# Inverting the delta rule's 16 by 16 diagonal blocks on VectorE instead of by three doubling levels

**Profiler page.** One profiled execution on the slowest core, in us unless ns is written; L12 is line 12 of the kernel. 1 busy time (PEld: TensorE's weight loads), 2 busy tenths in 40 slices (PEclk: granted clock), 3 DMA queues, 4 the chain that ended last, 5 costly groups with the idle time before them and its releaser, 6 DMA issues.

```text
span 355.8 us, 4960 instructions; the slowest of 8 cores (353.1 to 355.8 us)
## 1 busy us (share of the span) xinstructions
PE 329.7 (93%) x2070; PEld 202.7 (57%) x2070; DVE 164.9 (46%) x338; ACT 111.7 (31%) x204; POOL 39.2 (11%) x30
## 2 busy tenths in 40 slices
PE   8989999999999999898999998999998999998663
PEld 7658776665667666686798923436862433342110
DVE  0739999976744768687888250200220200020003
ACT  2624437465544007571443300134103200031000
POOL 0105322223221403120010000000000000000000
PEclk9999999999999999999999999999999999999998
DMA  7999654667397696985448699999999999999980
GB/s 154 360 350 338 216 187 135 221 162 233 117 286 267 174 284 174 293 290 188 168 127 288 210 295 340 351 341 340 337 337 345 350 323 337 324 354 343 341 286 31
DMA packets 14358, 94.24 MB, mean 265 GB/s; under 512 B 1600, under 2 KB 2112, under 8 KB 4224
## 3 DMA queue, kind: packets, MB, share of 16 engines
q1 hardware_dynamic: 13680, 90.00, 77.0%
q0 software_dynamic: 656, 3.93, 3.4%
HBM read 93.66 MB, written 0.26 MB: 264 GB/s over the span
## 4 chain that ended last, share of the span: by engine, by line
PE 72%; DMA 12%; DVE 10%; ACT 3%; issue 1%; POOL 1%; SPq 0%; DVEq 0%; ACTq 0%
PE banks L502 14%; DMA slot<-ffn_down 9%; PE banks L949 8%; PE banks L473 7%; PE banks L475 7%; PE banks L474 7%; DMA xraw<-xT 3%; PE banks L954 3%; PE banks L901 2%; PE banks L885 2%; PE banks L931 2%; PE banks L759 2%; DVE Xinv L1521 1%; PE banks L542 1%; PE banks L771 1%
## 5 line engine op out<-in xcount | busy, mean ns | idle before, releaser
L473 PE MATMUL banks<-xh,wlo 128*128 128x512 f32 x112 | 44.8, 400 | 1.7 <-ACT pads L1000 1.1
L475 PE MATMUL banks<-xh,whi 128*128 128x512 f32 x112 | 43.7, 390 | 0.0
L474 PE MATMUL banks<-xl,whi 128*128 128x512 f32 x112 | 43.7, 390 | 0.0
L426 POOL TENSOR_TENSOR wlo<-slot,whi 128x1024 fp32r<-128x1024 f32 x11 | 27.5, 2499 | 72.2 <-ACT whi L991 72.2
L969 PE MATMUL banks<-slot,hT 128*64 128x512 f32 x88 | 21.0, 602 | 8.6 <-DMA slot<-ffn_down 8.6
L949 PE MATMUL banks<-slot,xnT 128*64 128x512 f32 x128 | 28.9, 593 | 0.1
L1582 DVE BATCH_NORM_STATS2 small<-banks 128x6 f32<-128x512 f32 x3 | 2.1, 700 | 53.5 <-PE banks L969 31.1
L1280 DVE SCALAR_TENSOR_TENSOR kvT<-pads,cst,kvT 128x512 f32<-128x512 f32 x24 | 26.0, 1084 | 0.9
L473 PEld LDWEIGHTS banks<-xh,wlo 128*128 128x128 f32 x112 | 21.0, 188 | 9.0 <-issue 3.0
L475 PEld LDWEIGHTS banks<-xh,whi 128*128 128x128 f32 x112 | 21.0, 188 | 4.6
L474 PEld LDWEIGHTS banks<-xl,whi 128*128 128x128 f32 x112 | 21.1, 188 | 4.1
(11 more groups left out here) (319 smaller groups left out, 541.8 us busy)
## 6 DMA issues: line engine op xcount, KB each, us to landing
slot<-stream SPq DMA_DIRECT2D x48, 1024.0 KB, 11.5
slot<-ffn_main SPq DMA_DIRECT2D x16, 1024.0 KB, 20.7
slot<-ffn_down SPq DMA_DIRECT2D x11, 1024.0 KB, 32.1
slot<-ffn_rest SPq DMA_DIRECT2D x8, 768.0 KB, 21.2
cst<-table SPq DMA_DIRECT2D x1, 1097.0 KB, 16.2
slot<-stream SPq DMA_DIRECT2D x2, 512.0 KB, 7.6
xraw<-xT SPq DMA_DIRECT2D x2, 512.0 KB, 9.7
mT<-memT POOLq DMA_DIRECT2D x1, 1024.0 KB, 6.0
```

Source lines behind the costliest of these rows:

```text
L426: pool.tensor_tensor(wlo[:, n % 2, :], slots[at][:, (n % 2) * KD * P:(n % 2 + 1) * KD * P], whi[:, n % 2, :].bitcast(F32), ALU.subtract).t ...
L473: mm(ps, lo[:, c], xh[:, k, :], start=k == 0, stop=False)
L474: mm(ps, hi[:, c], xl[:, k, :], start=False, stop=False)
L475: last = mm(ps, hi[:, c], xh[:, k, :], start=False, stop=k == KD - 1)
```

**Starting point.**

| what | value |
|---|---|
| median of 3 runs | 358.29 us (357.90 to 359.03) |
| profiled execution, its own time | 357.47 us |
| its span on the slowest core (core 6) | 355.8 us |
| spans of the eight cores | 353.1 to 355.8 us |
| TensorE matmul busy | 329.7 us, 93% |
| VectorE busy | 164.9 us, 46% |
| ScalarE busy | 111.7 us, 31% |
| GpSimd busy | 39.2 us, 11% |
| moved from and to HBM | 93.9 MB, 264 GB/s over the span |

**Task.**

```python
decay = jnp.exp(jnp.where(incl, gc[..., :, None] - gc[..., None, :], -jnp.inf))
k_beta = k * beta[..., None]
a_mat = jnp.where(strict, jnp.einsum('bhnid,bhnjd->bhnij', k_beta, k) * decay, 0.0)
t_inv = lax.linalg.triangular_solve(eye + a_mat, jnp.broadcast_to(eye, a_mat.shape),
                                    left_side=True, lower=True, unit_diagonal=True)
u = jnp.einsum('bhnij,bhnjd->bhnid', t_inv, v * beta[..., None])
w = jnp.einsum('bhnij,bhnjd->bhnid', t_inv, k_beta * jnp.exp(gc)[..., None])
```

**Patch.** The 2 by 2 start and the levels 1, 2 and 3 of doubling are gone from TensorE and ScalarE. `inverse_of_blocks` on VectorE takes their place. The 16 matrices have 8 diagonal blocks of 16 by 16 each, 128 blocks, one to a partition. Four copies gather the blocks of `A2T` on the partitions' quarters in `diag`, a 32 by 32 block transpose brings each block's entries to one partition, and the inverse is made there by doubling with element products and sums along the free axis. The way back is the same in reverse, into `Xinv`, which GpSimd has set to zero. TensorE, ScalarE and VectorE then do the levels 4, 5 and 6 as before; the half products of level 4 and 5 now go to bank 5 and stand ahead of the odd transposes, and the side work is set between the stages anew. Value transposes and their copies move ahead of the compressed blocks' products. GpSimd cuts the decay ahead of the last low part, and gathers `A2Todd` twice instead of five times. The constant table is 508 columns shorter, and `gl`, `blk` have other places.

```diff
 C_IDENT, C_UPPER, C_ONES, C_PAIR, C_LEVEL = 0, P, 2 * P, 3 * P, 4 * P
-C_MASK = C_LEVEL + P + 5 * P
+C_MASK = C_LEVEL + 2 * P
...
+BLK = 16
+LEVELS = (4, 5, 6)
...
+        diag = reg("diag", [P, 512], XT + 16)
+        diag_t = reg("diag_t", [P, 512], XT + 18)
+        blkA = reg("blkA", [P, BLK * BLK], 7)
+        blkX = reg("blkX", [P, BLK * BLK], 8)
...
+            pool.wait_ge(w_lo, 3)
+            for n in range(3, N_WIN - 1):
+                w_low(n)
+
             for h in range(H):
                 pool.wait_ge(dexp_done, h + 1)
                 pool.affine_select(out=decay[:, h, :], in_=decay[:, h, :], compare_op=ALU.is_ge, fill=0.0,
                                    base=0, pattern=[[0, R], [1, P]], channel_multiplier=-1).then_inc(dmask_done, 1)
+            w_low(N_WIN - 1)
+            pool.wait_ge(gcb_ps, H)
+            pool.memset(Xinv[:, :, :], 0.0).then_inc(x_zero, 1)
             pool.wait_ge(win_ps, N_WIN)
             pool.dma_start(xown[:, :], x_own).then_inc(xown_loaded, 16)
-            for l in range(1, LV - 1):
-                pool.wait_ge(a2_done, H)
-                if l > 2:
-                    pool.wait_ge(z_ps, H * (l - 2))
+            pool.wait_ge(a2_done, H)
+            for l in (4, 5):
                 pool.tensor_copy(A2Todd[:, l % 2, :, :, :].rearrange("p h c (q b) -> p (h c q) b", b=1 << l),
                                  odd(A2T.rearrange("p h s -> p (h s)"), l)).then_inc(a2_odd, 1)
...
+            def inverse_of_blocks():
...
+                dve.wait_ge(a2_done, H)
+                for a in range(4):
+                    ch.do(dve.tensor_copy(diag[quarter(a), :].rearrange("p (i u b) -> p u b i", u=4 * R, b=2),
+                                          a_units[quarter(a), :, quarter(a)].rearrange("p u (b i) -> p u b i", b=2)))
+                ch.wait()
+                ch.link(dve.transpose(diag_t[:, :], diag[:, :]))
...
+                for b in (2, 4, 8):
+                    tmp = diag[:, 0:b * b * b].rearrange("p (r c k) -> p r c k", c=b, k=b)
+                    z = blkZ[:, 0:b * b].rearrange("p (r c) -> p r c", c=b)
+                    for q in range(BLK // (2 * b)):
...
+                        ch.link(dve.tensor_tensor(tmp, rows(a3, top), columns(x3[:, top, top]), ALU.mult))
+                        ch.link(dve.tensor_reduce(z, tmp, AX_X, ALU.add))
+                        ch.link(dve.tensor_tensor(tmp, rows(x3, low), columns(z), ALU.mult))
+                        ch.link(dve.tensor_reduce(x3[:, low, top], tmp, AX_X, ALU.add))
...
+                ch.link(dve.transpose(diag[:, :], diag_t[:, :]))
+                dve.wait_ge(x_zero, 1)
+                for a in range(4):
+                    last = dve.tensor_copy(x_units[quarter(a), :, quarter(a)].rearrange("p u (b k) -> p u b k", b=2),
+                                           diag[quarter(a), :].rearrange("p (k u b) -> p u b k", u=4 * R, b=2))
+                    if a < 3:
+                        ch.do(last)
+                last.then_inc(blk_inv, 1)
...
+            dve.wait_ge(rope_done, 1)
+            rope_keys(0)
+            dve.wait_ge(win_ps, N_WIN)
+            dve.wait_ge(blk_inv, 1)
+            for h in range(H):
+                x_odd_copy(4, h)
+            rope_keys(1)
```

More of the change, by code:

```diff
@@ new lines, in turn_odd, with merge @@
+            def turn_odd(n, h):
+                pe.wait_ge(x_odd, H * n + h + 1)
+                for m in range(2):
+                    last = turn(pb[h][:, chunk(m)], Xodd[:, h, 2 * m:2 * m + 2, :].rearrange("p c j -> p (c j)"), ident)
+                last.then_inc(y_ps, 1)
+            def merge(n, h):
+                pe.wait_ge(yi_done, H * n + h + 1)
+                pe.wait_ge(zi_done, H * n + h + 1)
+                for m in range(2):
+                    last = mm(pb[h][:, chunk(m)], Yodd[:, h, m, :], Zodd[:, h, m, :, :].rearrange("p g j -> p (g j)"),
+                              start=True, stop=True)
+                last.then_inc(x_ps, 1)
@@ new lines, in _ @@
+            pe.wait_ge(blk_inv, 1)
+            pe.wait_ge(a2_odd, 1)
+            for h in range(H):
+                half_products(0, h)
+            for h in range(H):
+                pe.wait_ge(*((own_turned, 1), (own_turned, 3), (vs_done, 1), (vs_done, 2))[h])
+                turn_odd(0, h)
+            pe.wait_ge(own_out, 4)
+            pe.wait_ge(hc4_done, 1)
+            mm(pb[6][:, 0:64], hc4[:, :], sel, start=True, stop=True).then_inc(h_ps, 1)
+            pe.wait_ge(sq_done, H + 1)
@@ new lines, in _ @@
+            mm(pb[7][:, 0:H * T], ones, q_t.rearrange("p h t -> p (h t)"), start=True, stop=True).then_inc(sq_ps, 1)
+            for h in range(H):
+                merge(0, h)
+            pe.wait_ge(a2_odd, 2)
+            for h in range(H):
+                pe.wait_ge(xi_done, h + 1)
+                half_products(1, h)
+            for h in range(H):
+                turn_odd(1, h)
+            pe.wait_ge(h_done, 1)
+            pe.wait_ge(own_loaded, 16)
+            mm(pb[6][:, 0:32], w2s[:, 0, :], hcmpT[:, 0:32], start=True, stop=True)
@@ new lines, in _ @@
+            mm(pb[6][0:32, 64:192], hcmpT[:, 32:64], w2s[:, 1, :], start=True, stop=True).then_inc(kc_ps, 1)
+            pe.wait_ge(q_l2, 1)
+            for h in range(H):
+                last = mm(pb[7][:, head(h, T)], kvT[:, h, chunk(R - 1)], qT[:, h, :], start=True, stop=True)
+            last.then_inc(kq_ps, 1)
+            for h in range(H):
+                merge(1, h)
+            pe.wait_ge(qn_roped, 1)
+            pe.wait_ge(win_roped, 2)
+            scores(0)
+            for h in range(H):
+                pe.wait_ge(xi_done, H + h + 1)
@@ L735, in _ @@
                 for c in range(R):
[L736 removed]
+                    last = turn(pb[h][:, chunk(c)], Xinv[:, h, chunk(c)], ident)
                 last.then_inc(y_ps, 1)
[L739 to L773 removed]
@@ L774, in _ @@
-            side(LV - 1)
-            for h in range(H):
-                pe.wait_ge(yi_done, H * LV + h + 1)
+            pe.wait_ge(kc_done, 3)
+            for g in range(2):
+                last = mm(pb[6][:, head(g, 32)], q_rows(g), kcmpT[:, :], start=True, stop=True)
+            last.then_inc(cs_ps, 1)
+            scores(1)
+            for h in range(H):
+                pe.wait_ge(yi_done, 2 * H + h + 1)
+                for c in range(R):
+                    last = mm(pb[h][T:P, head(c, T)], A2T[:, h, c * P + T:(c + 1) * P], even(Xinv[:, h, chunk(c)], 6),
+                              start=True, stop=True)
+                last.then_inc(z_ps, 1)
@@ new lines, in _ @@
+            pe.wait_ge(cs_sub, 2)
+            scores(2)
+            for h in range(H):
+                pe.wait_ge(zi_done, 2 * H + h + 1)
+                for c in range(R):
+                    last = mm(pb[h][0:T, head(c, T)], Zlast[T:P, h, c, :], Yinv[T:P, h, c * P + T:(c + 1) * P],
+                              start=True, stop=True)
+                last.then_inc(x_ps, 1)
+            pe.wait_ge(attn_done, 1)
+            scores(3)
+            for h in range(H):
+                pe.wait_ge(yi_done, 3 * H + h + 1)
@@ L1131, in cmp_exp @@
+            for h in range(H):
+                act.wait_ge(y_ps, 2 * H + h + 1)
+                act.activation(Yinv[:, h, :], pb[h], ACT.Copy).then_inc(yi_done, 1)
             def cmp_exp(g):
```

306 lines of the change are left out of this document (125 added, 181 removed).

**Estimate beforehand.** Bound: the last 140 us by transfers, whose start the recurrence gates, so an earlier recurrence moves the end. 13.2 us earlier less 1.5 for the clock gives 11.7; profiled 357.47 becomes 345.8, plus 0.82: 346.6 us, range 343 to 350.

**Effect.** The kernel now needs 2.5% less time.

The changed kernel takes 349.52 us (median of 4 runs, 348.92 to 349.83) against 358.22 for the kernel before on the same chip: a ratio of 0.975, 95% interval 0.9722 to 0.9778. That is 8.7 us less; 11.7 were forecast. The profiled execution took 348.92 us, with a span of 347.2 on core 0. In some executions of every kernel the cores of one die show a lower granted clock and the time is some per cent longer; ratios leave these executions out, the whole times in the table of the experiments do not.

What follows compares the result with a forecast made beforehand.

Steps and rivals of the forecast that it cites:

- A2T and the masks: Ahead of the last key products: TensorE's 0.44 us wait goes, A2T ready at 122.0 instead of 122.43.
- The block inverse: VectorE's chain of 45 instructions behind A2T: 15.2 us, plus 2.2 for interference, ending at 139.4 (bounds 137.2 and 143).
- the hold: GpSimd's two A2Todd copies stall a VectorE operation, at the inverse's last scalings and copies: 2.2 us charged.
- Is it hidden?: TensorE's windows, gates and compressed products end at 143.0, covering the inverse by 3.6 us.
- the mark: Start of the kdec products (L778), at 183.00 before; its shift was taken as the shift of the end.
- The queue behind the inverse: VectorE's ropes, Xodd copies and query convolution, then ScalarE: level-4 merge starts 11.6 us behind the inverse, at 151.0.
- the new thing: TensorE idle some 4.3 us ahead of the level-4 merge, from 145.7, called new in this kernel.
- From the merge to the mark and the clock: Level-4 merge to kdec products: 18.8 us, plus 1.5 for TensorE's clock falling after its idle gap (bounds 0 and 6).
- The tail: The closing weight loads, gated by the recurrence, then bandwidth-bound: the end moves by as much as the kdec products.
- The sum: Kdec products 13.2 us earlier less 1.5 for the clock: 11.7 us gained, 346.6 us forecast.
- two late ends: Late side of the whole time: 350 in the stated range, 351.7 with the inverse ending at 143 and 3 of clock.
- rival 1: Small or strided operations dear, queue eats gain: mark moves 152.6 - E (E: inverse's end); 350 to 357; chance 0.12.

Runs made afterwards that it cites:

- Run 11: The kernel of run 2 with plain strides in the inverse's block gathers and doubling products, values then not the inverse's: 345.05 us (one run).
- run 2: The changed kernel with the two A2Todd copies moved from GpSimd to ScalarE: 360.93 us, ratio 0.971 to the kernel before; the changed kernel took 363.04 there.
- run 4: The changed kernel with both window-key ropes moved behind the query convolution and level-4 spread on VectorE: 361.36 us, against 363.04 for the changed kernel there.
- run 5: The changed kernel with both window-key ropes left out, so keys stay unrotated: 358.26 us, against 363.04 for the changed kernel there.
- run 9: The changed kernel with A2Todd copies on ScalarE, one key rope ahead of the level-4 spread and one behind: 344.66 us, ratio 0.9625 to the kernel before.
- run 10: The changed kernel with six filler matmuls ahead of the level-4 odd transposes and three behind: 349.06 us, ratio 0.9743 to the kernel before.
- run 3: The changed kernel with six filler matmuls ahead of the level-4 odd transposes and nine behind: 364.00 us, ratio 0.9795 to the kernel before.

**Why the prediction came out as it did.**

**A2T and the masks.** The wait of 0.44 us went as forecast, and A2T ends at 121.8 in the mean of the cores, 122.3 before. For core 6 122.0 was forecast and 123.0 came; the cores scatter from 120.3 to 123.2, so the gain of 0.4 is seen in the wait and not in this time.

**The block inverse: this is the step that failed, by its prices.** The text had 15.2 us and 2.2 for the hold, 17.4; it is 20.6. Right were the transposes (0.69 forecast, 0.71), the sixteen tiny operations (0.20 from start to start), the reductions, and the size of the hold (2.2). Its place was not: the text had GpSimd's copies meet "the last scalings and copies of the inverse", and only because the chain ran late did they meet the large product. Whether scalings and copies, with one input from SBUF, would have been held, no row here shows, so the 2.2 came in part by luck. Mis-sized were "4 copies of 512 elements on 32 partitions, written with a stride: 0.43 each" and their four mates, which take 0.65 (+1.8 for eight), and "4 of 512 at 0.69", of which the two products take 1.05 and 1.10 (+0.8). The products of 64 elements are 0.27 and not 0.22 (+0.2). The last 0.4 are hand-overs around the memsets and the transposes, and the last two scalings, which read by columns (0.83 for 0.7). Run 11 shows the stride as the cause. The text had named it as what no row covers, and had 0.69 as the upper bound of a copy; it took the lower one, from the cast of 512, because that was the nearest by count. But the cast reads and writes its elements in a row. For the products it took the reduction's price with no upper bound at all.

The Trainium skill ("VectorE: DVE Perf Modes", The perf-mode tier table and the formula ahead of it) puts an fp32 copy at twice the rate of an fp32 operation with two tensor inputs and gives 691 ns for such an addition of 512 elements. The rows agree where both are read in a row (0.44 and 0.69 in run 11); with strides of 128, 64 and 32 bytes within the partition they do not (0.65, 1.05, 1.10), and the rows decide.

**Is it hidden?** Right, but by 0.1 us and not by 3.6: the compression products end 20.7 us behind A2T (21.0 forecast), the inverse 20.6. As forecast, this was not what decides: run 2 takes 2.2 off a covered inverse, and the mark comes 2.2 sooner.

**The queue behind the inverse.** Right: 11.6 us to the level-4 merge were forecast, 11.85 measured (143.75 to 155.60). "It stands idle for some 4.3 us" came as 3.15 + 4.84, since the inverse was late and the stop inside the half products was not foreseen. But to call the idle TensorE the new thing was the lesser half of it. The wait that matters is VectorE's list; runs 4, 5 and 9 show that its order is worth 2 us or more, and its length nearly all that one takes off, until TensorE's gap is met.

**From the merge to the mark and the clock.** 18.8 and 1.5 were forecast, 20.3; measured 19.5. The clock fell as said. On core 0 of run 10, where it did not, the merge begins 11.2 us behind the inverse and the mark 18.0 behind that: so the clock costs 1.5 from the merge to the mark, as charged, and 0.7 ahead of the merge, which the text had not. The work itself takes 18.0, where 18.8 was charged.

**The tail.** Right: 8.65 at the mark, 8.7 at the end.

**The sum.** The mark was forecast at 171.3 (169.8 and 1.5 of clock) and stands at 173.5 in the mean. The inverse took 3.2 more; A2T came 0.2 sooner and the way from the inverse to the mark was 0.8 shorter, two small errors of the other sign, which is luck. The last 0.8 of the 3.0 us that the change gave less than forecast lie in the base: the text counted from core 6, with the mark at 183.0, where the mean of the cores was 182.2. The time of 349.5 lies inside the stated 343 to 350, near its late end. The text's two late ends do not agree either: its own sum for them gives 351.7. What happened is the mechanism of rival 1 at a small size: the strided operations were dear, and the queue behind passed it on. Rival 1's formula, with the measured E of 142.4 and 1.5 of clock, gives 358.3 - 10.2 + 1.5 = 349.6.

**What to carry to other kernels.**

When a chain moves to an engine whose work is in order, write out that engine's list to the next mark, and look for work that nobody near waits for. Here 5.7 us of ropes were moved into the places where VectorE waits for TensorE, and the copies that held it were given to ScalarE; together that gave 4.5 us more, beside the 8.7 of the change itself. Price an operation from a row with the same access pattern and not only the same count; a stride inside the partition cost half as much again for copies and for products. And a gap that is hidden today is a floor for tomorrow: read TensorE's "issue" gaps before summing two gains.

**What the runs showed of the hardware that was not expected.**

- TensorE stopped inside a group of products for 1.4 to 4.1 us with no wait in the program, always behind the same instruction. It went on 2 to 3 us behind a 0.02 MB packet of the queue for instructions. The stop came 20 matmuls earlier when 20 more stood ahead. Where it had a wait of 3.49 us at that point anyway, the stop was gone.
- On VectorE, copies of 512 fp32 elements took 0.65 us with a stride of 128 bytes on one side and 0.44 without; products took 1.05 with one operand read at a stride of 64 bytes and 0.69 without.
- A product of VectorE with two SBUF inputs took 3.31 us beside two copies of GpSimd (2.03 us) and 1.10 without them.
- Filler matmuls started while the clock was down ran at half speed and overran their gap: twelve took 4.13 us on core 0 in run 3, where the granted clock was 0.50 from 148 to 150 us, and 2.86 on core 0 in run 10, where it stayed at 1.00.
